# Tokens of all experts picked on TensorE from on-chip activations, 19 weight slots, wide experts moved

**Profile.** The page is one execution under the profiler, slowest core; times in us unless marked ns, Lnnn a source line. Parts: engine busy times, 40 slices in busy tenths (PEclk is TensorE's granted clock), DMA queues, the critical chain, the costliest instruction groups (busy, mean ns, idle before and its releaser), DMA issues.

```text
span 1122.4 us, 13886 instructions
## 1 busy us (share of the span) xinstructions
PE 1001.9 (89%) x5464; PEld 611.9 (55%) x5464; DVE 499.2 (44%) x809; ACT 259.1 (23%) x341; POOL 133.1 (12%) x239
## 2 busy tenths in 40 slices
PE   4999999999999999999989999999787777788763
PEld 3986988698689859998782232333222222122211
DVE  3598989789888978656651010001000000000024
ACT  2532244143323333563211011010000000000002
POOL 3020230022022003000120000010000000000010
PEclk9999999999999999999979999999999999999987
DMA  9663885386467529854878999999999999999991
GB/s 218 217 237 101 266 287 192 138 294 229 159 216 259 201 80 304 252 203 164 316 259 295 399 396 379 394 398 399 389 409 397 400 399 394 397 411 409 409 330 51
DMA packets 121380, 326.79 MB, mean 291 GB/s; under 512 B 8714, under 2 KB 46010, under 8 KB 121296
## 3 DMA queue, kind: packets, MB, share of 16 engines
q1 hardware_dynamic: 101600, 263.95, 63.7%
q0 software_dynamic: 19440, 61.43, 16.8%
q10 hardware_dynamic: 272, 0.47, 0.2%
HBM read 293.31 MB, written 33.22 MB: 291 GB/s over the span
## 4 chain that ended last, share of the span: by engine, by line
PE 58%; DMA 23%; DVE 10%; SPq 3%; ACT 3%; issue 1%; DVEq 0%; ACTq 0%
PE bank L856 34%; PE bank L917 15%; DMA wslot<-in_w_up_dram 11%; DMA wslot<-in_w_down_dram 10%; PE bank L924 4%; DVE lo L1276 3%; SPq L590 3%; DVE cT L1579 2%; PE bank L897 2%; DMA wslot<-in_w_gate_dram 2%; DMA x_in<-in_x_prompt_dram 1%; PE bank L1157 1%; DVE st L1723 1%; PE bank L992 1%; ACT hi L1271 1%
## 5 line engine op out<-in xcount | busy, mean ns | idle before, releaser
L917 PE MATMUL bank<-wslot,xg 128*64 128x512 f32 x1024 | 247.4, 616 | 46.1 <-DMA wslot<-in_w_gate_dram 25.5
L917 PEld LDWEIGHTS bank<-wslot,xg 128*64 128x64 f32 x1024 | 67.6, 139 | 203.0 <-issue 116.8
L856 PE MATMUL bank<-xT_hi,hi 128*128 128x336 f32 x512 | 164.9, 322 | 3.1 <-DVE lo L1276 1.7
L856 PE MATMUL bank<-xT_hi,lo 128*128 128x336 f32 x512 | 162.8, 318 | 0.0
L856 PE MATMUL bank<-xT_lo,hi 128*128 128x336 f32 x512 | 162.6, 318 | 0.0
L1276 DVE TENSOR_TENSOR lo<-raw,hi 128x2048 fp32r<-128x2048 f32 x56 | 128.3, 2291 | 68.0 <-ACT hi L1271 34.8
L917 PE MATMUL bank<-wslot,hT 128*64 128x512 f32 x512 | 123.8, 615 | 26.0 <-DMA wslot<-in_w_down_dram 25.8
L1271 ACT ACTIVATE hi<-raw 128x2048 fp32r<-128x2048 f32 x47 | 90.0, 1914 | 194.7 <-PE bank L856 174.3
L1579 DVE SCALAR_TENSOR_TENSOR cT<-W,vec,cT 128x336 f32<-128x336 f32 x240 | 118.6, 562 | 0.0
L1903 DVE COPY xg<-bank 128x256 f32<-128x256 f32 (+1 forms) x16 | 7.3, 458 | 222.2 <-PE bank L897 214.8
L856 PEld LDWEIGHTS bank<-xT_hi,hi 128*128 128x128 f32 x512 | 97.7, 191 | 4.0 <-DVE lo L1276 2.0
(11 more groups left out here) (286 smaller groups left out, 1185.3 us busy)
## 6 DMA issues: line engine op xcount, KB each, us to landing
wslot<-in_w_gate_dram SPq DMA_DIRECT2D x64, 1024.0 KB, 18.2
wslot<-in_w_up_dram SPq DMA_DIRECT2D x64, 1024.0 KB, 18.8
wslot<-in_w_down_dram SPq DMA_DIRECT2D x64, 1024.0 KB, 18.7
raw<-in_w_in_dram SPq DMA_DIRECT2D x40, 1024.0 KB, 6.6
st<-in_state_ret_dram POOLq DMA_DIRECT2D x32, 512.0 KB, 4.8
out_dram<-st POOLq DMA_DIRECT2D x32, 512.0 KB, 4.5
raw<-in_w_ret_o_dram SPq DMA_DIRECT2D x8, 1024.0 KB, 5.4
x_slots<-zeros POOLq DMA_DIRECT2D x9, 512.0 KB, 4.1
```

What stands on the lines that cost most here:

```text
L856: i = pe.matmul(out, a, b, start=s, stop=e)
L917: last = pe.matmul(out[LOW * n:LOW * n + LOW, :], x[:, 2 * q + i, 0:LOW], w[:, i, n, :], start=q == 0 and i == 0, stop=q == 3 and i == 1)
```

**Old kernel.**

| | before |
|---|---|
| time, median of 3 (lowest, highest) | 1126.58 us (1125.11, 1129.24) |
| profiled execution, its own time and its span | 1124.61 us, 1122.4 us |
| busy: PE, DVE, ACT, POOL | 1001.9, 499.2, 259.1, 133.1 us |
| moved over the span | 326.79 MB, mean 291 GB/s |
| first expert matmul starts | 590.28 us |
| last weights are waited for until | 1089.69 us |
| reads of the token table | 12 of 256 KB, 3 of 384 KB |
| scatter into the table | 6 indirect transfers, issued 581.8 to 588.1 us |

**Computes.**

```python
gsel = argmax(max(probs.reshape(-1, 4, 4), -1), -1)      # one group of four experts per token
vals, idx = top_k(in_group, 2); wts = vals / sum(vals)
for e in range(16):
    he = silu(xt @ w_gate[e]) * (xt @ w_up[e])
    y = y + gates[:, e:e + 1] * (he @ w_down[e])
x = layernorm(alpha * x + y)
```

**Change tried.** x_slots, its zeroing, the scatter and the read back are gone. For each position VectorE builds a one-hot matrix `pk` from the tokens' slot numbers, TensorE multiplies it with x1 (tokens as the moving side), ScalarE copies the result to `xs`, TensorE transposes it, and VectorE writes `xg`. x1 is scaled in place to y after the last picking. There are 19 slots, the two new ones loaded once x1 is complete. Positions 0 and 1 have 64 slots, positions 6 and 10 are wide. The gain and bias of the last normalisation are loaded late, into a weight slot.

```diff
-        slot_at = (... + [raw_at + 8192 * i for i in range(6)] + [m_at])
+        slot_at = (... + [raw_at + 8192 * i for i in range(6)] + [m_at, phase, ln_at])
-        y = at("y", phase, [TT, NT, D])
+        y = x1
         def wide(e):
-            return e < WIDE
+            return e in WIDE_AT          # (6, 10)
...
+                elif i < 17:
+                    sp.wait_ge(group_done, WOUT.done("w12"))
                 else:
-                    sp.wait_ge(group_done, WOUT.done("w12"))
+                    sp.wait_ge(x1_ready, NT)
...
+                sp.wait_ge(group_done, read_last(BACK_AT + NT))
+                ln2_in(ln2_late)
...
-                for k in range(2):
-                    for t in range(NT):
-                        pool.indirect_dma_start(x_slots, bass.IndirectOffsetOnAxis(slot[:, k, t:t + 1], 0), x1[:, t, :], None
-                                                ).then_inc(scattered, 16)
-                pool.wait_ge(scattered, 16 * 2 * NT)
...
                 def tokens(e):
-                    n = CAP if wide(e) else LOW
-                    pe.wait_ge(xg_full[e % 2], 16 * ((e + 1) // 2))
-                    for j in range(2):
-                        b = bank[5 + j]
-                        turn(GAT, f"x{e}.{j}", 0, [(b[:, k * n:(k + 1) * n], half_rows(xg_tok[0:n, e % 2, :], 2 * j + k // 2, k % 2), n) for k in range(4)])
+                    pe.wait_ge(picks_ready, NT + e)
+                    p = pk if e else picks
+                    room(GAT, f"s{e}", 0)
+                    for t in range(NT):
+                        for n in range(2):
+                            last = pe.matmul(bank[5][LOW * n:LOW * n + LOW, :], p[:, t, 0:LOW], x1[:, t, 512 * n:512 * n + 512], start=t == 0, stop=t == NT - 1)
+                    last.then_inc(group_done, 1)
+                    if wide(e):
+                        room(GAT, f"r{e}", 0)
+                        for t in range(NT):
+                            for n in range(2):
+                                last = pe.matmul(bank[4][32 * n:32 * n + 32, :], p[:, t, LOW:CAP], x1[:, t, 512 * n:512 * n + 512], start=t == 0, stop=t == NT - 1)
+                        last.then_inc(group_done, 1)
+                def tokens_turn(e):
+                    evacuated(f"s{e}")
+                    turn(GAT, f"x{e}", 0, [(bank[6][:, (2 * a + i) * 128:(2 * a + i + 1) * 128], half_rows(xs, a, i), 128)
+                                           for a in range(2) for i in range(2)])
...
-                pe.wait_ge(picks_ready, NT)
-                for j in range(2):
-                    room(GAT, f"x0.{j}", 0)
-                    b = bank[5 + j]
-                    for k in range(4):
-                        for t in range(NT):
-                            last = pe.matmul(b[:, k * CAP:(k + 1) * CAP], half_rows(x1[:, t, :], 2 * j + k // 2, k % 2), picks[:, t, :],
-                                             start=t == 0, stop=t == NT - 1)
-                    last.then_inc(group_done, 1)
+                tokens(0)
+                keep_warm(2)
+                tokens_turn(0)
                 keep_warm(2)
...
                         if q == 1 and e < NE - 1:
                             tokens(e + 1)
+                        if q == 2 and e < NE - 1:
+                            tokens_turn(e + 1)
...
+                def pick(e):
+                    n = CAP if wide(e) else LOW
+                    if e > 1:
+                        last = f"r{e - 1}" if wide(e - 1) else f"s{e - 1}"
+                        dve.wait_ge(group_done, GAT.done(last))
+                    link(dve.tensor_scalar(from_first[:, :, :], gs[:, 1:3, :], float(FIRST_ROW[SEAT[e]]), None, ALU.subtract))
+                    link(dve.tensor_tensor(pk[:, :, 0:n], row[:, 0:n].unsqueeze(1).to_broadcast([TT, NT, n]),
+                                           from_first[:, 0, :].unsqueeze(2).to_broadcast([TT, NT, n]), ALU.is_equal))
+                    for t in range(NT):
+                        i = dve.scalar_tensor_tensor(pk[:, t, 0:n], row[:, 0:n], from_first[:, 1, t:t + 1], pk[:, t, 0:n], ALU.is_equal, ALU.add)
+                        count(i) if t < NT - 1 else link(i)
+                    dve.sem_inc(picks_ready, 1)
...
-                dve.tensor_scalar(y[:, :, :], x1[:, :, :], ALPHA, None, ALU.mult).then_inc(y_begun, 1)
+                    if e == NE - 2:
+                        dve.tensor_scalar(y[:, :, :], x1[:, :, :], ALPHA, None, ALU.mult).then_inc(y_begun, 1)
```

More of the change, by code:

```diff
@@ L23 @@
 CAP, LOW = 96, 64
-WIDE = 4
-SORTED = NE - 2
-FIRST_ROW = [CAP * min(e, WIDE) + LOW * max(e - WIDE, 0) for e in range(NE + 1)]
+FIXED, WIDE_AT = 2, (6, 10)
+SORTED = NE - FIXED
+SEAT = list(range(FIXED))
+for _e in range(FIXED, NE):
+    SEAT.append(FIXED + WIDE_AT.index(_e) if _e in WIDE_AT else _e + sum(a > _e for a in WIDE_AT))
+FIRST_ROW = [LOW * e + (CAP - LOW) * min(max(e - FIXED, 0), len(WIDE_AT)) for e in range(NE + 1)]
 PAST = 2048
@@ L184, in program @@
             y_prompt, y_sample, new_ret_prompt, new_conv_prompt, new_ret_sample, new_conv_sample,
-            x_slots, y_slots):
+            y_slots):
     f32, f32r = mybir.dt.float32, mybir.dt.float32r
@@ L209, in program @@
         vec2 = sb("vec2", [128, 40])
-        zeros = sb("zeros", [128, 128])
         csum = sb("csum", [128, T])
@@ L293, in program @@
         slot_at = ([late_at, late_at + 8192, persistent, cT_at, cT_at + 8192] + [c_at + 8192 * i for i in range(5)]
-                   + [raw_at + 8192 * i for i in range(6)] + [m_at])
+                   + [raw_at + 8192 * i for i in range(6)] + [m_at, phase, ln_at])
         NSLOT = len(slot_at)
         wslot = [at(f"wslot{i}", a, [128, 2048]) for i, a in enumerate(slot_at)]
-        y = at("y", phase, [TT, NT, D])
+        y = x1
         x1T_f = at("x1T_f", x1T_at, [128, KT, T])
@@ L307, in program @@
         row = sb("row", [TT, CAP])
-        slot = sb("slot", [TT, 2, NT], mybir.dt.int32)
         most = sb("most", [TT, 1])
@@ L327, in program @@
         early_w = sb("early_w", [TT, 2, NT])
+        early_f = sb("early_f", [TT, 2, NT])
+        from_first = sb("from_first", [TT, 2, NT])
         mst = sb("mst", [TT, NT, 12])
@@ L330, in program @@
         assert base[0] <= phase
-        base[0] = phase + 2 * 4 * NT * D - 4 * NT * D
-        xg_tok = sb("xg_tok", [CAP, 2, D])
+        base[0] = phase + 8192
         yo = sb("yo", [128, 2, 512])
-        assert base[0] <= c_at
+        assert base[0] <= phase + 4 * NT * D
         base[0] = c_at + 5 * 8192
         sgt = sb("sgt", [128, 512])
-        picks = at("picks", c_at + 5 * 8192, [TT, NT, CAP])
+        picks = at("picks", c_at + 5 * 8192, [TT, NT, LOW])
         assert base[0] <= m_at
@@ L353, in program @@
         back = sb("back", [128, T])
+        xs = sb("xs", [128, 512])
+        xs_wide = sb("xs_wide", [64, 512])
+        pk = sb("pk", [TT, NT, CAP])
         assert base[0] <= raw_at
@@ L421, in expert_groups @@
                 if q == 1 and e < NE - 1:
-                    names += [f"5x{e + 1}.0", f"6x{e + 1}.1"]
+                    names += [f"5s{e + 1}"] + [f"4r{e + 1}"] * wide(e + 1)
+                if q == 2 and e < NE - 1:
+                    names += [f"6x{e + 1}"] + [f"2v{e + 1}"] * wide(e + 1)
                 if q == 1 and e == NE - 3:
@@ L425, in expert_groups @@
             return names + ([f"7h{e}"] + down(e) if e == NE - 1 else [])
-        GAT = Stage(X1T, ["5x0.0", "6x0.1"] + sum((expert_groups(e) for e in range(NE)), []))
+        GAT = Stage(X1T, ["5s0", "6x0"] + sum((expert_groups(e) for e in range(NE)), []))
         FIN = Stage(GAT, ["2f00", "4f01", "5f10", "6f11", "0f20", "1f21"])
@@ L451, in program @@
         assert BACK_AT + NSLOT >= len(ORDER)
+        ln2_late = at("ln2_late", slot_at[(BACK_AT + NT) % NSLOT], [TT, 2, D])
         y_back = [at(f"y_back{t}", slot_at[(BACK_AT + t) % NSLOT], [TT, 2, D]) for t in range(NT)]
@@ L496, in program @@
         hhi_ready, hlo_ready = sem("hhi_ready"), sem("hlo_ready")
-        zeroed, zero_ready = sem("zeroed"), sem("zero_ready")
-        most_ready, slots_ready, scattered = (sem(n) for n in ("most_ready", "slots_ready", "scattered"))
+        most_ready = sem("most_ready")
         gathered = [sem(f"gathered{t}") for t in range(NT)]
@@ L502, in program @@
         shift_ready, y_scaled = (sem(n) for n in ("shift_ready", "y_scaled"))
-        xg_full = [sem(f"xg_full{i}") for i in range(2)]
         chosen_ready = sem("chosen_ready")
@@ L622, in _, with ln2_in @@
                 early_unit(i)
-            sp.wait_ge(x1_ready, NT)
-            sp.dma_start(ln2_bc[:, 0, :], ln2_g.to_broadcast([TT, D])).then_inc(s_ln2, 16)
-            sp.dma_start(ln2_bc[:, 1, :], ln2_b.to_broadcast([TT, D])).then_inc(s_ln2, 16)
+            def ln2_in(to):
+                sp.dma_start(to[:, 0, :], ln2_g.to_broadcast([TT, D])).then_inc(s_ln2, 16)
+                sp.dma_start(to[:, 1, :], ln2_b.to_broadcast([TT, D])).then_inc(s_ln2, 16)
```

(113 more changed lines are left out.)

**Forecast.** Weight traffic at 400 GB/s was taken to bound the kernel from the first expert on. Gains of 10.8 + 5.2 + 0.7 + 5 + 2 less 2.3 gave 21.4 us, rounded up to 22: 1104 us, from 1095 to 1113.

**Outcome.** Run time went down by 3.4%.

The kernel takes 1090.2 us after the change and 1127.9 us before (medians): ratio 0.966, 95% interval 0.9631 to 0.9689, so 37.7 us less. 1104 us had been forecast, from 1095 to 1113.

The account below looks back on a forecast made before the run.

Parts of the forecast that it names:

- the price of the token reads: Between first and last expert: reads of picked tokens, 12 of 256 KB and 3 of 384 KB, removed; 10.8 us saved.
- The rate of 400 GB/s: From the first expert on: weight transfers run at 400 GB/s, busy share 1.03, and bound the kernel.
- held loads: At the start: the four wide experts held the loads a little under full rate; an estimated 2 us gained.
- The start: Experts 0 and 1 at 64 slots free the first slot without extra 32-slot matmuls; loads restart at 591, 5 us earlier.
- The two slots: Before the first expert: two more slots take 2 MB of weights while queues are half idle; 5.2 us gained.
- The wide experts: Two fewer: 0.26 MB less stored, 0.7 us; four at the start held loads, 2 us; the remaining two carried by slots.
- results: On the load path: two wide experts fewer store 0.26 MB less; 0.7 us gained.
- late gain and bias: During the last weights: 0.9 MB of the last normalisation's gain and bias now come then; 2.3 us lost.
- the zeroing: Zeroing lay in time with room; removing it gives nothing.
- the scatter: Scatter lay in time with room; removing it gives nothing.
- The rival on the other side: Picking matmuls at half clock, 7.4 us; TensorE needs about 30 us per expert, end some 1139 us; slower given 0.02.

**Why the prediction was wrong.**

The direction and the place were right: the loads of the experts' weights set the pace, and most of the gain is transfer time. The size was not: 22 us were forecast and 37.7 measured, which puts the time below the stated range.

**The step that failed is the price of the token reads.** The forecast took their 4.3 MB at 400 GB/s, 10.8 us. But while 64 rows of 4 KB land in 64 partitions, the weight transfers beside them slow down too: from 700 to 1000 us, windows of 10 us that hold a whole such read moved some 366 to 384 GB/s, those without 406 to 412, at the same DMA share. With 15 such reads put back as idle traffic, into a buffer that nobody uses, the changed kernel (cut to 17 slots for the room) went from 1092.1 to 1110.5 us: 18.4 us, about half of the whole gain, for 3.93 MB whose bytes are worth 9.6 us. That these reads are gone is the main cause of the measured outcome. The source of the rows is not the reason (as many rows taken from the weight matrices: 1110.7 us), nor their size (the same bytes split into 128 partitions, in as many packets of the same size: 1102.9 us; 4.19 MB in whole rows of 4 KB into 128 partitions: 1101.8 us). The landing is: into 128 partitions the reads cost about their bytes. The rate of 400 GB/s that the forecast took as the limit was itself the mean of 409 without and 380 with a read.

The Trainium skill, "SBUF — State Buffer", section "Door 1: The DMA port swizzle", has a rule that bears on this: partitions 0 to 63 reach 8 of the 16 ports. The runs agree as far as they go, 18.4 us against 10.8 and 9.7 us for the landing in 64 and in 128 partitions; that the ports are the reason, none of them shows.

In what follows the load stretch is the time from the first weight load into a slot that an expert has freed to the matmuls on the second unit of the last down matrix: 493.4 us before the change, 464.1 after. The forecast had 16.4 us less for it, and 29.3 were measured. Of these, 17.0 us are the worth of 6.95 MB that were not moved, and 12.3 come from a mean rate of 404 GB/s and not 394, where the forecast, but for 2 us of held loads, had one rate for both kernels.

**The start was undersized, and its time hit by luck.** The forecast put the first load into a freed slot at 591 us, 5 us earlier; it came at 591.1. But in the profiled execution the first picking began 3.1 us later than before, at 581.1 us; in the profiles of the other variants of the changed kernel the load came between 587.7 and 590.7 us. From the first picking to that load the change gave 8.3 us, not 5: 4.0 since the first expert no longer has the 32-slot matmuls that hold its slots, which the forecast had seen, and 4.3 since the first picking with the tokens as the moving side takes 8.0 us up to the first expert matmul and not 12.3, which it had left out although the picking was on the chain of waits. These two are read from the traces; no run puts either back.

**The two slots** came out as forecast in the trace: 5.2 us of the load stretch (469.3 us with 17 slots, 464.1 with 19). The medians, 1092.1 and 1090.2 us, can't separate this from nothing. A higher rate from more loads in flight is refuted: 406 to 412 GB/s with 17 as well.

**The wide experts** were rightly held small: with four of them at positions 2, 4, 6 and 8 the changed kernel took 1088.6 us, no more than with two (1090.2).

**What stays open.** With the reads put back and 17 slots the load stretch is 487.8 us, and before the change it was 493.4. The forecast had 0.4 us for what is left (results, held loads, late gain and bias). The stretch moved 194.3 MB before and 193.2 MB with the reads put back, so some 2.7 of the 5.6 us are bytes and the other 2.9 a lower rate. The three reads of 384 KB, which came back as 256 KB, and four wide experts in a row at the start are the differences; their parts were not separated. The load stretch closes by construction: 18.5 + 5.2 + 5.6 = 29.3 us. That the zeroing gives nothing is borne out to about 1 us (the kernels that zero the table and read it into 128 partitions cost 1.2 us more and 0.5 us less than their bytes); the scatter was not put back.

**The rival on the other side**, picking matmuls so slow that TensorE sets the pace, did not come: the pickings take 2.58 us an expert at full clock (estimated: 1.9, and 7.4 in the rival), and TensorE passes an expert in 645.48 - 620.82 = 24.7 us (forecast: 24). The rival's 1139 us is also more than its own figures give: 14 experts of 30 us and 2 of 42 from 590 us on, and the 33 us behind the last weights, end at some 1127 us of the span.

**What to carry to other kernels.**

Where loads set the pace, price a side transfer by what the total rate does while it runs, not by its bytes alone: cut the stretch into windows shorter than the distance between two of them, and compare those with and without. A DMA share of 1.0 says only that the engines are occupied. If small loads must run beside a saturated stream, try letting them land in all 128 partitions before removing them: here that alone was worth 7.6 us of the 18.4 us that 15 reads cost.

**What was not expected of the hardware.**

- One read of 256 KB into 64 partitions brought the total rate to 299 and 270 GB/s in two windows of 1 us, at DMA shares of 1.10 and 1.05. On average of 15, such a read cost 1.2 us in place of 0.64.
- Stores of results from 64 partitions to memory, 2 x 128 KB an expert, do not do this: the two windows of 10 us around one such pair in the changed kernel with 17 slots moved 408 and 412 GB/s.
- TensorE's work per expert had room for the picking, but it was close: in the changed kernel it is busy all the time from 640 to 700 us, and the loads still run at 410 GB/s.
